# Order of VectorE's small work in a one-core transformer kernel: layer norm, inverse roots, retention and the last norm

## The diff under test

Four edits. In the layer norm the low part of tile j comes behind the scaling of tile j + 3, not behind all eight scalings. The first block's last inverse root is copied into PSUM (rms_p), and the two small VectorE operations that multiplied two SBUF operands take one of them from there; GpSimd's wait for the inverse root ahead of its second pair of low parts in the first up layer is gone. At the end, the last tile's squares go straight from ScalarE to TensorE, which adds them to the sum of the seven others in PSUM, and VectorE's last eight operations read the inverse root's row from PSUM, where ScalarE copied it to SBUF before. In retention, the high and low parts of the first two heads move behind the masks of the third head.

```diff
--- before.py
+++ after.py
@@ -52,6 +52,7 @@
 TAPS_UNDER_GATE = 3
 RMS_EPS = 1e-6
 LN_EPS = 1e-5
+LN_LEAD = 3
 NEG_INF = -1e30
 MASK = 2.0 ** 100
 ROPE_BASE = 10000.0
@@ -264,6 +265,7 @@
         return slice(SOFT_AT[pair % 2][r][e], SOFT_AT[pair % 2][r][e] + SPAN[r])
 
     ps = nc.alloc_psum_tensor("ps", [P, 8, SEQ], f32)
+    rms_p = ps[:, 4, 0:ST]
     k_spill = nc.dram_tensor("k_spill", [P, KD, SEQ], f32).ap()
     v_spill = nc.dram_tensor("v_spill", [P, ST, D_MODEL], f32).ap()
 
@@ -560,13 +562,7 @@
             pool.wait_ge(lo_ready, first[f"out{l}"] + 3)
             low_part(f"out{l}", 1, 1)
         for n in range(2):
-            if n == 0:
-                low_pair("up0", 0)
-                pool.wait_ge(rms_t_ready, sum_no["up0"] + 1)
-                with pool.Fori(1, phase_chunks["up0"] // 2) as i:
-                    low_pair("up0", i)
-            else:
-                low_parts(f"up{n}")
+            low_parts(f"up{n}")
             low_parts(f"down{n}")
             if n == 0:
 
@@ -948,7 +944,7 @@
                 sb_high(SB_HIGHS[i])
         layer("o", squares_of_two("up3"), second_rounded=True)
         feed_forward(3, "final")
-        norm_root("final")
+        root_of("final")
 
 
     @block.vector
@@ -989,7 +985,7 @@
             if norm == "up0":
 
                 then(nc.vector.reciprocal(root_t, root_t))
-                nc.vector.tensor_tensor(rms_t, rms_t, root_t, ALU.mult).then_inc(rms_t_ready, 1)
+                nc.vector.tensor_tensor(rms_t, rms_p, root_t, ALU.mult).then_inc(rms_t_ready, 1)
             else:
                 nc.vector.reciprocal(rms_t, root_t).then_inc(rms_t_ready, 1)
 
@@ -1105,17 +1101,24 @@
             clear_sum(next_norm)
             if split_no.get(next_split):
                 dve.wait_ge(x_split, KD * split_no[next_split])
-            with Loop(dve, 0, KD // 2, {link: 2 if next_split else 0}) as i:
+            def tile(j, s):
+                dve.wait_ge(chunk_done, first[down] + 2 * j + 2)
+                nc.vector.scalar_tensor_tensor(out=x[:, j, :], in0=ps[:, 2 * s, :], scalar=0.5,
+                                               in1=x[:, j, :], op0=ALU.mult, op1=ALU.add)\
+                    .then_inc(x_updated, 1)
+                if next_split:
+                    dve.wait_ge(x_updated, updates[next_norm] + j + 1)
+                    split(j, next_gain, x_split)
+
+            last = next_norm == "final"
+            with Loop(dve, 0, KD // 2 - last, {link: 2 if next_split else 0}) as i:
                 for s in range(2):
-                    j = 2 * i + s
-                    dve.wait_ge(chunk_done, first[down] + 2 * j + 2)
-                    nc.vector.scalar_tensor_tensor(out=x[:, j, :], in0=ps[:, 2 * s, :], scalar=0.5,
-                                                   in1=x[:, j, :], op0=ALU.mult, op1=ALU.add)\
-                        .then_inc(x_updated, 1)
-                    if next_split:
-                        dve.wait_ge(x_updated, updates[next_norm] + j + 1)
-                        split(j, next_gain, x_split)
-                    add_squares(next_norm, j, 4)
+                    tile(2 * i + s, s)
+                    add_squares(next_norm, 2 * i + s, 4)
+            if last:
+                tile(KD - 2, 0)
+                add_squares(next_norm, KD - 2, 4)
+                tile(KD - 1, 1)
             dve.wait_ge(x_updated, updates[next_norm] + KD)
 
 
@@ -1274,10 +1277,20 @@
                         ret_gate(n)
                 if i < ATT_UNITS:
                     att_inverted(i)
+            def ret_parts(i, s):
+                y, j = tmp[:, 2 + s, :], 4 + 2 * i + s
+                dve.wait_ge(ret_scaled, RET_HEADS * l + 2 * i + s + 1)
+                then(nc.vector.tensor_copy(y_hi[:, j, :], y))
+                then(nc.vector.tensor_tensor(y_lo[:, j, :], y, y_hi[:, j, :].bitcast(f32), ALU.subtract))
+                nc.vector.memset(scratch, 0.0).then_inc(y_split, 1)
+
             for i in range(RET_HEADS // 2):
                 h0 = RET_HEADS * l + 2 * i
                 dve.wait_ge(decay_loaded[i], 16 * (l + 1))
                 for s in range(2):
+                    if i and s:
+                        ret_parts(i - 1, 0)
+                        ret_parts(i - 1, 1)
                     dve.wait_ge(ret_values, h0)
                     for kt in range(ST):
                         dve.wait_ge(ret_scores, ST * (h0 + s) + kt + 1)
@@ -1293,26 +1306,25 @@
                                                  ALU.mult))
                 for s in range(2):
                     y = tmp[:, 2 + s, :]
-                    j = 4 + 2 * i + s
                     dve.wait_ge(ret_rows, h0 + s + 1)
                     nc.vector.tensor_tensor(y, y, ps[:, 4 + s, :], ALU.mult).then_inc(ret_scaled, 1)
-                    dve.wait_ge(ret_scaled, h0 + s + 1)
-                    then(nc.vector.tensor_copy(y_hi[:, j, :], y))
-                    then(nc.vector.tensor_tensor(y_lo[:, j, :], y, y_hi[:, j, :].bitcast(f32), ALU.subtract))
-                    nc.vector.memset(scratch, 0.0).then_inc(y_split, 1)
+                    if i == RET_HEADS // 2 - 1:
+                        ret_parts(i, s)
 
             if l == 0:
                 update_two("out0", "att_in1", split_gain="norm1")
             else:
                 update_two("out1", "final_gain", split_gain="ffn1_norm0", gain="final_gain")
                 invert_root("final_gain")
+                dve.wait_ge(rms_t_ready, sum_no["final_gain"] + 1)
+                then(nc.vector.tensor_copy(rms_p, rms_t))
                 clear_sum("up0")
                 for j in range(KD):
                     add_squares("up0", j, 4 + j % 2)
 
                 dve.wait_ge(sums_done, sum_no["up0"] + 1)
                 then(nc.vector.tensor_tensor(square_t, ps[:, 6, 0:ST], rms_t, ALU.mult))
-                nc.vector.tensor_tensor(square_t, square_t, rms_t, ALU.mult).then_inc(square_t_ready, 1)
+                nc.vector.tensor_tensor(square_t, square_t, rms_p, ALU.mult).then_inc(square_t_ready, 1)
 
         feed_forward(0, "up0", "pw1", "pw1", "mix_norm0")
 
@@ -1398,13 +1410,15 @@
         nc.vector.reciprocal(ln_inv_t, ps[:, 4, 0:ST]).then_inc(ln_inv, 1)
         dve.wait_ge(centred, KD)
         dve.wait_ge(ln_rows, 1)
-        for j in range(KD):
-            nc.vector.tensor_tensor(conv_out[:, j, :], conv_out[:, j, :], ps[:, 5, :], ALU.mult)\
-                .then_inc(ln_scaled, 1)
-        for j in range(KD):
-            dve.wait_ge(ln_hi, j + 1)
-            nc.vector.tensor_tensor(ln_y_lo[:, j, :], conv_out[:, j, :], ln_y_hi[:, j, :].bitcast(f32),
-                                    ALU.subtract).then_inc(y_split, 1)
+        for i in range(KD + LN_LEAD):
+            if i < KD:
+                nc.vector.tensor_tensor(conv_out[:, i, :], conv_out[:, i, :], ps[:, 5, :], ALU.mult)\
+                    .then_inc(ln_scaled, 1)
+            if i >= LN_LEAD:
+                j = i - LN_LEAD
+                dve.wait_ge(ln_hi, j + 1)
+                nc.vector.tensor_tensor(ln_y_lo[:, j, :], conv_out[:, j, :], ln_y_hi[:, j, :].bitcast(f32),
+                                        ALU.subtract).then_inc(y_split, 1)
         update_two("pw2", "up1", "b_pw2", "ffn2_norm0")
 
         feed_forward(1, "up1", "k", "k", "kv_norm")
@@ -1512,10 +1526,10 @@
         update_two("o", "up3", split_gain="ffn2_norm1")
         feed_forward(3, "up3", "final", None, None)
         invert_root("final")
-        wait_rms("final")
+        dve.wait_ge(rms_row_done, sum_no["final"] + 1)
         for j in range(KD):
             nc.vector.scalar_tensor_tensor(out=x[:, j, :], in0=x[:, j, :], scalar=col("final_norm", j),
-                                           in1=rms_b[:, :], op0=ALU.mult, op1=ALU.mult).then_inc(x_updated, 1)
+                                           in1=ps[:, 7, :], op0=ALU.mult, op1=ALU.mult).then_inc(x_updated, 1)
 
 
     @block.tensor
@@ -1981,7 +1995,15 @@
         out_layer("o", "up3", (o_hi, o_lo))
         layer("up3", "up3", "up3")
         down_layer(3, "final")
-        norm_sums("final")
+        pe.wait_ge(squares_summed, KD * sum_no["final"] + KD - 1)
+        for c in range(ST):
+            nc.tensor.matmul(ps[:, 6, c:c + 1], sq_sum[:, P * c:P * (c + 1)], ones[:, 0:1], start=c == 0, stop=False,
+                             skip_group_check=True)
+        pe.wait_ge(squares_ready, KD * norm_no["final"] + KD)
+        for c in range(ST):
+            ins = nc.tensor.matmul(ps[:, 6, c:c + 1], tmp[:, 4, P * c:P * (c + 1)], ones[:, 0:1], start=False,
+                                   stop=True, skip_group_check=True)
+        ins.then_inc(sums_done, 1)
         norm_rows("final")
 
     block_cm.__exit__(None, None, None)
```

## The program it belongs to

```python
def chunkwise_retention(q, k, v, cos, sin):      # 4 heads of 128
    ...
    o = rms_norm(o_intra + o_inter)
    return o.reshape(b, s, h * dv)

def hybrid_layer(x, ...):
    hn = rms_norm(x, norm_gain)
    ...
    y = jnp.concatenate([ya * silu(ag), yr * silu(rg)], axis=-1)
    return x + y @ w_out

def first_block(x, ...):
    for layer in range(DEPTH):
        x = hybrid_layer(x, ...)
    return rms_norm(x, final_gain)

def conformer_conv(x, ...):
    a, gate = jnp.split(x @ w_pw1 + b_pw1, 2, axis=-1)
    h = depthwise_conv(a * jax.nn.sigmoid(gate), 31 taps) + b_dw
    h = jax.nn.silu(layer_norm(h, ln_g, ln_b))
    return h @ w_pw2 + b_pw2

def second_block(x, ...):
    for layer in range(DEPTH):
        h = h + 0.5 * swiglu_ffn(rms_norm_2(h, ffn1_norm[layer]), ...)
        u = rms_norm_2(h, mix_norm[layer])
        h = h + (conformer_conv(u, ...) if layer < N_A else attention(u, ...))
        h = h + 0.5 * swiglu_ffn(rms_norm_2(h, ffn2_norm[layer]), ...)
    return rms_norm_2(h, final_norm)
```

## Where the time went without the edit

| | before |
|---|---|
| time, median of 3 runs | 2548.33 us (2547.02 to 2550.63) |
| the profiled execution: time, span | 2546.55 us, 2544.8 us |
| PE (TensorE matmul) busy | 2505.1 us, 98% of the span |
| DVE (VectorE), ACT (ScalarE), POOL (GpSimd) busy | 1015.0, 743.8, 977.7 us |
| chain that ended last | PE 69%, DVE 4%, issue 2%, ACT 1%, POOL 1% |
| one product, 128x512, high by high, x_hi and w_hi | 395 ns, mean of 2048 |
| granted clock of TensorE, 1094.1 to 1099.7 us, 1099.73 to 1103.7 us and 1103.7 to 1112.0 us | 0.50, 0.50, 0.98 |

### Its profile

The page is one execution under the profiler, slowest core; times in us unless marked ns, Lnnn a source line. Parts: engine busy times, 40 slices in busy tenths (PEclk is TensorE's granted clock), DMA queues, the critical chain, the costliest instruction groups (busy, mean ns, idle before and its releaser), DMA issues.

```text
span 2544.8 us, 30345 instructions
## 1 busy us (share of the span) xinstructions
PE 2505.1 (98%) x11718; PEld 1985.1 (78%) x11718; DVE 1015.0 (40%) x1525; ACT 743.8 (29%) x994; POOL 977.7 (38%) x319
## 2 busy tenths in 40 slices
PE   9999999999999999989999999999999999999998
PEld 7777887777888888468888888888888767888886
DVE  5363615457223217864223110422311676422301
ACT  4454225523222222142222222222222563222221
POOL 3322243213444442124444434444444663344442
PEclk9999999999999999999999999999999999999999
DMA  4222132212222233502222233322223111222222
GB/s 158 100 83 83 67 116 78 98 41 85 103 93 90 92 102 109 143 34 99 99 99 79 91 111 122 129 97 99 84 91 139 68 34 50 99 99 98 79 91 78
DMA packets 42322, 235.84 MB, mean 93 GB/s; under 512 B 5504, under 2 KB 5504, under 8 KB 21888
## 3 DMA queue, kind: packets, MB, share of 16 engines
q1 hardware_dynamic: 42096, 232.60, 26.6%
q10 hardware_dynamic: 144, 2.10, 0.2%
HBM read 222.86 MB, written 6.29 MB: 90 GB/s over the span
## 4 chain that ended last, share of the span: by engine, by line
PE 69%; DVE 4%; issue 2%; ACT 1%; POOL 1%; SPq 0%; DMA 0%; DVEq 0%; POOLq 0%
PE ps L1525 22%; PE ps L1527 22%; PE ps L1526 21%; PE ps L1856 1%; PE ps L1950 1%; DVE tmp L1462 1%; PE ps L1936 0%; DVE tmp L1456 0%; DVE conv_out L1363 0%; POOL soft_lo L619 0%; ACT tmp L917 0%; POOL w_lo L520 0%; SPq L484 0%; DVE w_lo L1040 0%; PE ps L1539 0%
## 5 line engine op out<-in xcount | busy, mean ns | idle before, releaser
L520 POOL TENSOR_TENSOR w_lo<-raw,w_hi 128x2048 fp32r<-128x2048 f32 (+1 forms) x204 | 864.4, 4237 | 1394.2 <-ACT w_hi L648 1356.6
L1525 PE MATMUL ps<-x_hi,w_hi 128*128 128x512 f32 x2048 | 808.5, 395 | 5.1 <-DVE x_lo L1143 2.4
L1527 PE MATMUL ps<-x_hi,w_lo 128*128 128x512 f32 x2048 | 798.1, 390 | 0.0
L1526 PE MATMUL ps<-x_lo,w_hi 128*128 128x512 f32 x2048 | 797.3, 389 | 0.0
L648 ACT ACTIVATE w_hi<-raw 128x2048 fp32r<-128x2048 f32 (+1 forms) x216 | 377.6, 1748 | 297.4 <-PE ps L1527 293.9
L1525 PEld LDWEIGHTS ps<-x_hi,w_hi 128*128 128x128 f32 x2048 | 384.5, 188 | 101.6 <-issue 16.6
L1527 PEld LDWEIGHTS ps<-x_hi,w_lo 128*128 128x128 f32 x2048 | 384.4, 188 | 81.5
L1526 PEld LDWEIGHTS ps<-x_lo,w_hi 128*128 128x128 f32 x2048 | 384.8, 188 | 76.5
L1087 DVE TENSOR_TENSOR tmp<-ps,rms_b 128x512 f32<-128x512 f32 x88 | 60.8, 691 | 589.5 <-PE ps L1527 578.9
L1525 PE MATMUL ps<-hid_hi,w_hi 128*128 128x512 f32 x704 | 278.1, 395 | 0.0
L1527 PE MATMUL ps<-hid_hi,w_lo 128*128 128x512 f32 x704 | 278.1, 395 | 0.0
(11 more groups left out here) (211 smaller groups left out, 2459.2 us busy)
## 6 DMA issues: line engine op xcount, KB each, us to landing
raw<-in_w_up SPq DMA_DIRECT2D x88, 1024.0 KB, 4.9
raw<-in_w_down SPq DMA_DIRECT2D x64, 704.0 KB, 4.1
raw<-in_w_feat SPq DMA_DIRECT2D x23, 1024.0 KB, 4.9
raw<-in_w_pw SPq DMA_DIRECT2D x12, 1024.0 KB, 5.1
raw<-in_w_tok SPq DMA_DIRECT2D x8, 1024.0 KB, 4.9
raw<-in_w_out SPq DMA_DIRECT2D x8, 1024.0 KB, 4.9
shifted<-conv_in SPq DMA_DIRECT2D x80, 67.5 KB, 2.1
bias<-in_bias_t SPq DMA_DIRECT2D x8, 512.0 KB, 5.9
```

The source lines that it names most:

```text
L520: nc.gpsimd.tensor_tensor(w_lo[:, s, 0:w], raw[:, s, 0:w], w_hi[:, s, 0:w].bitcast(f32), ALU.subtract).then_inc(lo_ready, 1)
L1525: nc.tensor.matmul(out, hi, src_hi, start=start, stop=False, skip_group_check=True)
L1526: nc.tensor.matmul(out, hi, src_lo, start=False, stop=False, skip_group_check=True)
L1527: return nc.tensor.matmul(out, lo, src_hi, start=False, stop=stop, skip_group_check=True)
```

## A guess before measuring

TensorE, busy for 98% of the span, was taken as the bound, so only its waits could be won: 2.4 + 1.3 + 2.0 + 0.8 = 6.5 us off 2548.33 gives 2541.8 us, between 2539.3 and 2544.8.

## Timing with the edit

New time over old: 0.9971, so close to no change.

| | before | after |
|---|---|---|
| time, median of 9 runs each, taken side by side | 2549.29 us | 2542.21 us (2540.04 to 2543.83) |
| ratio, 95% interval | | 0.9971 (0.9963 to 0.9979) |
| the profiled execution: time, span | 2546.55, 2544.8 us | 2542.88, 2541.1 us |

The change takes 7.1 us off the medians, 0.28%; the forecast counted from the earlier median of 2548.33.

A forecast was written before the change was run, and what follows sets the result against it.

The forecast's parts named there:

- Layer norm, forecast 2.4 us: Layer norm: with the low part behind the fourth scaling, it is ready about 1097.3, not 1099.73; 2.4 us less.
- the wait ends 2.4 us earlier: Layer norm: TensorE's 5.72 us idle time before the first low part shortens by 2.4 us.
- this is kept: Layer norm: later parts come every 1.37 us, as fast as TensorE takes them at full clock, so the 2.4 us stay won.
- up to 1.5 us more: Layer norm: possible extra gain if TensorE's clock falls for a shorter time than before.
- End, forecast 1.3 us: Kernel end: some 0.65 us from the last sum of squares leaving the chain, 0.60 from the row's copy going.
- Retention, forecast 2.0 us: Retention: of 2.5 us waiting for masked scores in four waits, about 1.0 us a layer is won over two layers.
- the first mask to start 1.2 us earlier: Retention: two pairs of parts leave the path to the first mask, which starts 1.2 us earlier.
- First up layer, forecast 0.8 us: First up layer: GpSimd no longer waits for the inverse root; 0.8 of TensorE's 3.0 us waits for low parts goes.
- the next wait stays: First up layer: TensorE's next wait for GpSimd hangs on VectorE's scaling of x and stays.
- The strongest way to the other side: First up layer: GpSimd blocks VectorE up to 4.6 us; also second head's masks delayed; 5 us given back, about 2549 us.

## Afterwards

### Why the prediction was right, and where its sum was off

I forecast 6.5 us less, 2541.8 us; the measured median is 2542.21, 7.1 us (0.37 to 0.21%) below before. The mechanism held: TensorE stands still for less time at the four places. That the sum came out so close is in part luck: in the profiled run the end won 0.9 us more than forecast, the other three places 1.0 us less.

**The cause.** TensorE works for 98% of the span, so the change pays where it cuts a wait of TensorE, and at the very end. Four cuts at separate places make the gain. In the profiled run they are 2.22 us at the end, 2.01 in the layer norm, 1.42 in retention and 0.73 in the first up layer, together 6.4. With the layer norm's part alone the kernel was 0.9986 of before (0.9977 to 0.9995), with that part undone 0.9985 (0.9976 to 0.9994); within their intervals the two add up to the whole, 0.9971. With the end's part alone it was 0.9999 (0.9990 to 1.0008), a gain too small for the time to show. Retention and the first up layer were not run by themselves, but the four traces with the new order in retention gain 1.42 to 1.49 us there and the three without it nothing (within 0.07), and the three with the first up layer's part as it is gain 0.72 to 0.77 and the three without it nothing (within 0.02). The remaining 0.7 us between 6.4 and 7.1 is less than the 4 to 6 us by which runs of one kernel differ, and its place is open.

**Layer norm, forecast 2.4 us.** The step "the wait ends 2.4 us earlier" held: 5.72 us became 3.34. The step "this is kept" missed in the profiled pair, by 0.4 us. TensorE comes out of the wait at half clock in both kernels (granted 0.50), and in this pair 12 products met it where 10 had, from 1095.12 to 1100.36 us where it was 1099.73 to 1104.11. At a spacing of 0.43 us and not 0.23 the two give back 0.4 us: 2.38 - 0.4 = 2.0. But this is chance of the two executions as far as the traces show: four traces with the long wait had 10, 11, 8 and 13 such products, three with the short wait 12, 13 and 7, and these three won 2.0, 1.3 and 2.9 us against the one trace of before. That a shorter wait by itself costs slow products is not shown. The forecast allowed up to 1.5 us more if the clock were at half for a shorter time. It was: granted 0.50 for 6.8 us and not 10.2. Yet nothing more was won in this pair, since the clock fell later in the wait (2.9 us behind the start of the rows, and 1.0 before), so that 5.2 us of the half clock lay on products and 4.4 before. With three products of no use in that wait, the clock was at half under them and back at full for the products behind, and the stage was 1.67 us shorter still; that is one trace, and the time of that kernel (0.9967 of before, 0.9956 to 0.9978) can't be told from 0.9971.

**End, forecast 1.3 us.** Two terms were right: the root came 0.76 us earlier (forecast 0.65), the copy of 0.60 us went. The term that the sum had left out is TensorE's clock: the eight matmuls of the last row took 1.16 us where they took 1.99, 0.83 us more won (0.76, 0.63 with the handover of the copy and 0.83 make the 2.22). It is not a lasting gain, and not the work of the early sums: the kernel before with small products in the same wait ran its row in 2.08 us. In the changed kernel the row is done at 2533.1 us and the clock falls some 0.8 us later; the end alone, put into the kernel before, had the same early sums, its row at half clock (2.08 us), and won 0.94 us. Over five traces the end won 2.22, 2.21, 1.10, 0.94 and 0.94 us: 2.2 where the row came before the clock fell, about 1.0 where it came behind (in the two of 0.94 VectorE's inverse was 0.36 us late besides).

**Retention, forecast 2.0 us.** The mechanism was right and the size was not: 1.42. I took the first mask to start 1.2 us earlier by VectorE's own work, but it now waits 1.67 us for the first score, which TensorE makes only behind its products of the output projection. In each layer one wait of 0.98 us became 0.24; the wait of 0.49 ahead of the second head's values stayed. The forecast let all 1.2 us of VectorE's earlier start count.

**First up layer, forecast 0.8 us.** Measured 0.73, but not as forecast. GpSimd's low part starts at 603.40 and no longer behind the inverse root, and the wait of 0.87 us for it is gone; past that place TensorE's lead on the kernel before has grown by 1.2 us. The step "the next wait stays" missed: that wait grew from 0.55 to 0.99 us and gave back 0.44, since the low part that it is for came only 2.6 us earlier in the trace and TensorE 3.1. The forecast also did not see that GpSimd's late low part had held a large VectorE multiplication with both operands in SBUF: 1.44 us before, ending 0.55 us behind GpSimd's operation, and 0.69 us after. The strongest way to the other side, that GpSimd's earlier low part blocks VectorE's small operations, was real, and the copy in PSUM kept it away: with the same two small operations reading both operands from SBUF, one of 0.16 us took 3.57, until GpSimd was done, TensorE waited 3.12 us for it, and the stage was 2.66 us longer than before the change. The Trainium skill's page "SBUF — State Buffer", section "SBUF: two separate sides", says that a VectorE operation with two SBUF inputs and a GpSimd operation that reads SBUF share a port pair, and that the second one fully blocks; this case's trace agrees, with 3.57 us against 0.16 us for the operation with an operand in PSUM.

**What the one profile hides.** The spans of the two profiled executions are only 3.7 us apart, since in that of the changed kernel TensorE's clock was at half (granted 0.51) for some 7 us at the entry of the last attention, a stage that is the same in both, at a cost of 2.8 us. In eight traces that stage took 0, 1.4 or 2.8 us more, also in kernels that changed nothing ahead of it but one stage. The Trainium skill's page "TensorE: Matmul & The Clock Gate", section "What's actually happening", says of the start of a kernel that the number of slow matmuls differs between runs of one kernel. The traces here are of different kernels with the same work at that place; they show the like inside a kernel, with those 0, 1.4 and 2.8 us and with 8 to 13 slow products behind one and the same wait in the layer norm.

### What to carry to other kernels

Where TensorE is busy almost throughout, add up its waits one by one, and take from each what the next engine in line still holds back: a table load, a score that TensorE itself makes late. Behind a wait some products run at half clock, here 7 to 13 of them behind a wait of 3.3 us and 8 to 13 behind one of 5.7, so one pair of traces can show 1.3 or 2.9 us for the same cut of 2.4: compare several traces before a difference is put down to the change. A small VectorE operation on the critical path should have one operand in PSUM if GpSimd reads SBUF at that time: 0.16 us here, and 3.57 with both in SBUF.

### What was not expected of the hardware

- Three products of 128x512 in the layer norm's wait did not hold the clock: it was granted at 0.56 under them. In that trace it was back at 1.00 at the first real product, where it was at 0.50 for 5.2 us without them.
- The clock at the entry of the last attention falls in some executions and not in others behind the same wait of 1.1 us: granted 1.00 in one trace and 0.51 in the other. What decides it was not tested. In one trace without a fall there it fell 130 us later, behind a wait of 0.98 us.
- VectorE's inverse followed ScalarE's root after 0.11 us in one trace and after 0.47 us in another, with the same instructions around it. It stayed open.
